# A hybrid decoder block on eight cores: attention masks as a minimum on VectorE, attention rounds spaced wider, final-norm rounds later in the down product

## What was changed

The second score matmul goes; the mask tiles hold 3e38 where a key is allowed and 0 where not, and VectorE takes the minimum of the exponentials and the mask in place, in a round of its own after the exponential (stage 1). The value product moves from stage 2 to 3, the division from 3 to 4, the square from 4 to 5, the normalising from 6 to 7, the transpose from 7 to 9; attention takes 17 rounds in place of 15, with cost 2.1 for the first eight and 1.0 for the others in place of 1.5 for all, and the span of the placement ends at 0.955 in place of 0.94. The final-norm rounds of the chunk before go from `dn` rounds 1, 5, ... 29 to rounds 15, 17, ... 29. ScalarE does a one-column exponential ahead of the attention and a one-column SiLU ahead of the up product.

```diff
 DB = [(0, 4), (4, 8), (8, 12), (12, 16), (16, 20), (20, 22)]
 NB = len(DB)
+ATT = 17
 A_KIND = ["q", "q", "q", "q", "k"] + ["xs", "gb", "gc"] * 4
 ROPE_AT = {4: 0, 7: 1, 10: 2, 13: 3, 16: 4}
...
     for t in range(23):
         yield ("win", t), 2.2
-    for t in range(15):
-        yield ("att", t), 1.5
+    for t in range(ATT):
+        yield ("att", t), 2.1 if t < 8 else 1.0
     for t in range(11):
         yield ("wo", t), 2.2
...
     for u in range(8 * NB + 2):
         yield ("dn", u), 1.05
-        if c > 0 and u % 4 == 1 and u < 32:
-            yield ("fin", u // 4), 0.0
+        if c > 0 and u % 2 == 1 and 15 <= u < 31:
+            yield ("fin", (u - 15) // 2), 0.0
 
 
 FFN_COST = sum(cost for _, cost in ffn_rounds(1))
 EARLY_TAB = [("tab", 0), ("tab", 1)]
-SPANS = [(("tab", "n1", "t1", "win"), 0.02, 0.63), (("att", "wo", "t2"), 0.66, 0.94)]
+SPANS = [(("tab", "n1", "t1", "win"), 0.02, 0.63), (("att", "wo", "t2"), 0.66, 0.955)]
 
 
...
             elif kind == "fin" and t < 4:
                 sq_at["fn", c, t] = len(sq_at) + 1
-            elif kind == "att" and t >= 5 and t % 2 == 1 and t <= 11:
-                sq_at["at", c, (t - 5) // 2] = len(sq_at) + 1
+            elif kind == "att" and t >= 6 and t % 2 == 0 and t <= 12:
+                sq_at["at", c, (t - 6) // 2] = len(sq_at) + 1
 
         def ring_loads(n, first, ring):
...
 
             uses = []
-            for t in range(15):
-                for stage, u in skewed(8, 8)[t]:
-                    if stage == 7 and u % 2 == 1:
+            for t in range(ATT):
+                for stage, u in skewed(8, 10)[t]:
+                    if stage == 9 and u % 2 == 1:
                         uses.append(("yt", u // 2))
                     elif stage == 0 and (c, u) != (0, 0):
...
                                                rhs=ones_b[:], start=cc == 0, stop=cc == 3)
                         ins.then_inc(pe_ss, 1)
-                    for stage, u in skewed(8, 8)[t]:
+                    for stage, u in skewed(8, 10)[t]:
                         qb, g = divmod(u, 2)
                         if stage == 0 and (c, u) != (0, 0):
...
                                          lhsT=kr[ksl][64 * kg:64 * kg + 64, kcol * 128:(kcol + 1) * 128],
                                          rhs=qr[64 * kg:64 * kg + 64, :, qb * 128:(qb + 1) * 128], start=True,
-                                         stop=False)
-                            for kg in range(2):
-                                e.matmul(ps[places[kg][0]][:, :], lhsT=ident_b[:], rhs=maskb[1 - kb][:],
-                                         start=False, stop=True).then_inc(pe_sc, 1)
-                        elif stage == 2:
-                            q.wait_ge(ac_exp, exps(c, 2 * qb + 2))
+                                         stop=True).then_inc(pe_sc, 1)
+                        elif stage == 3:
+                            q.wait_ge(dv_mk, exps(c, 2 * qb + 2))
                             if u < 2:
                                 q.wait_ge(dv_rcv, c + 1)
...
                                                    rhs=Vaug[vsl][:, vt, g, :], start=kb == kk[0], stop=kb == 1)
                             ins.then_inc(pe_pv, 1)
-                        elif stage == 7 and g == 1:
+                        elif stage == 9 and g == 1:
                             bank, before = att_bank(c, ("yt", qb))
                             q.wait_ge(dv_yn, 4 * c + qb + 1)
...
                         e.activation(out=ysq[cc], in_=yTc[:, cc, :], func=AF.Square).then_inc(ac_ysq, 1)
                 elif kind == "att":
-                    for stage, u in skewed(8, 8)[t]:
+                    if t == 0:
+                        e.activation(out=warm[:, 0:1], in_=halfpi[:, 0:1], func=AF.Exp)
+                    for stage, u in skewed(8, 10)[t]:
                         qb, g = divmod(u, 2)
                         if stage == 0 and (c, u) != (0, 0):
...
                                 e.activation(out=pT[qb % 2 * 4 + 2 * (u % 2) + kg], in_=ps[bank][:, :], func=AF.Exp,
                                              scale=0.125).then_inc(ac_exp, 1)
-                        elif stage == 4 and g == 1:
+                        elif stage == 5 and g == 1:
                             q.wait_ge(dv_ya, 8 * c + u + 1)
                             square("at", c, qb, yat[qb % 2][:], 512)
-                        elif stage == 7 and g == 1:
+                        elif stage == 9 and g == 1:
                             bank, _ = att_bank(c, ("yt", qb))
                             q.wait_ge(pe_yt, 4 * c + qb + 1)
...
                     square("n2", c, tt, xin[:, xs(c, tt), :], D)
                 elif kind == "up":
+                    if t == 0:
+                        e.activation(out=warm[:, 1:2], in_=halfpi[:, 0:1], func=AF.Silu)
                     if 1 <= t <= NJ:
                         j = t - 1
...
                 e.tensor_scalar(out=maskb[i_][:].rearrange("p (h q) -> p h q", h=4),
                                 in0=cst_f[:, 256 + i_ * 128:256 + (i_ + 1) * 128].unsqueeze(1).broadcast_to([128, 4, 128]),
-                                scalar1=-1.0, scalar2=30000.0, op0=ALU.add, op1=ALU.mult)
+                                scalar1=3.0e38, scalar2=None, op0=ALU.mult)
             e.memset(ones_b[:], 1.0)
             e.memset(halfpi[:], math.pi / 2)
...
                         e.tensor_scalar(out=ss["rc"][:, sK * 4:sK * 4 + 4], in0=ps[7][:, 0:4], scalar1=1.0 / 512,
                                         scalar2=EPS, op0=ALU.mult, op1=ALU.add).then_inc(dv_rcv, 1)
-                    for stage, u in skewed(8, 8)[t]:
+                    for stage, u in skewed(8, 10)[t]:
                         qb, g = divmod(u, 2)
-                        if stage == 3:
+                        if stage == 1 and (c, u) != (0, 0):
+                            for kg in range(2):
+                                q.wait_ge(ac_exp, exps(c, u) + kg + 1)
+                                p = pT[qb % 2 * 4 + 2 * (u % 2) + kg]
+                                e.tensor_tensor(out=p, in0=p, in1=maskb[1 - u % 2][:], op=ALU.min).then_inc(dv_mk, 1)
+                        elif stage == 4:
                             n = 8 * c + u
                             hs = slice(g * 4, (g + 1) * 4)
...
                                             in1=rec[:, hs].unsqueeze(2).broadcast_to([128, 4, 64]),
                                             op=ALU.mult).then_inc(dv_ya, 1)
-                        elif stage == 6 and g == 1:
+                        elif stage == 7 and g == 1:
                             i = sK * 4 + qb
                             q.wait_ge(gp_r["at"], 4 * c + qb + 1)
...
                         e.tensor_tensor(out=ry["rc"][:, sK * 4:sK * 4 + 4], in0=ss["rc"][:, sK * 4:sK * 4 + 4],
                                         in1=nhalf[:], op=ALU.pow).then_inc(gp_r["rc"], 1)
-                    if t >= 5 and t % 2 == 1 and t <= 11:
-                        root("at", c, (t - 5) // 2, 1.0 / 512)
+                    if t >= 6 and t % 2 == 0 and t <= 12:
+                        root("at", c, (t - 6) // 2, 1.0 / 512)
                 elif kind == "fin":
                     if t < 4:
```

More of the change, by code:

```diff
@@ L277, in build_nc @@
         halfpi = sb("halfpi", [128, 1])
+        warm = sb("warm", [128, 2])
         d_small = sem("d_small")
@@ L335, in build_nc @@
         dv_rcv = sem("dv_rcv")
+        dv_mk = sem("dv_mk")
         dv_den = sem("dv_den")
```

## What the kernel has to compute

```python
h = rms_norm(x, norm1_g) * (1.0 + sc1) + sh1
q, k, v, gb, gc, xs = split(h @ w_in + b_in)          # 512, 128, 128, 512, 512, 512 columns
q, k = rope(q, positions), rope(k, positions)
# sliding-window attention, in blocks of 128 queries against their own and the block before
diff = qi + BLOCK - kj
band = (diff >= 0) & (diff < WINDOW)
valid = band & ((blk > 0) | (kj >= BLOCK))
scores = where(valid, scores / 8, -1e30)
probs = softmax(concat([scores, sink]))[..., :-1]
y_attn = probs @ v
y_conv = gc * causal_dwconv3(gb * xs, conv_w)
y = concat([rms_norm(y_attn, g_a), rms_norm(y_conv, g_c)])
x = x + g1 * (y @ w_o)

h = rms_norm(x, norm2_g) * (1.0 + sc2) + sh2
gate, val = split(h @ w_up)
f = silu(causal_dwconv3(gate, ffn_conv_w, ffn_conv_b)) * val
x = x + g2 * (f @ w_down)
return rms_norm(x, final_norm_g)
```

## Baseline

| what | value |
| --- | --- |
| time, median of 3 runs | 3062.07 us (3061.97 to 3065.76) |
| time of the profiled execution | 3078.14 us |
| its span, slowest of 8 cores | 3076.6 us (3046.7 to 3076.6) |
| TensorE busy | 2866.9 us (93%), 15620 matmuls |
| VectorE busy | 1712.0 us (56%), 3595 instructions |
| ScalarE busy | 1352.9 us (44%), 2174 instructions |
| GpSimd busy | 384.8 us (13%), 788 instructions |
| chain of work that ended last | TensorE 82%, DMA 6%, issue 4%, ScalarE 3%, GpSimd 2%, VectorE 2% |
| mean granted TensorE clock, slowest core | 0.970 |

### Its profile

How to read it: one execution, slowest core, us unless ns; L and a number is a source line. 1 busy time by engine, 2 the same in 40 slices (tenths; PEclk the granted TensorE clock), 3 DMA queues, 4 the chain that set the end, 5 groups by cost and what they waited for, 6 DMA issues and landing times.

```text
span 3076.6 us, 50214 instructions; the slowest of 8 cores (3046.7 to 3076.6 us)
## 1 busy us (share of the span) xinstructions
PE 2866.9 (93%) x15620; PEld 1355.1 (44%) x15620; DVE 1712.0 (56%) x3595; ACT 1352.9 (44%) x2174; POOL 384.8 (13%) x788
## 2 busy tenths in 40 slices
PE   2558999999999999999999999999999999999997
PEld 1233444444444444444444444444444444444443
DVE  2535755556565655556565555656465565646553
ACT  3246433454435445443444444453444545344432
POOL 0011120201102020110202011020201002020101
PEclk9769879999999999999999999999999999999999
DMA  8968864454545555454554545454454545545344
GB/s 251 292 208 276 271 206 141 139 160 129 169 141 158 149 147 152 135 165 134 165 154 138 161 135 164 131 164 152 142 161 141 158 124 177 149 145 154 110 144 140
DMA packets 269683, 502.31 MB, mean 163 GB/s; under 512 B 21424, under 2 KB 130992, under 8 KB 268272
## 3 DMA queue, kind: packets, MB, share of 16 engines
q1 hardware_dynamic: 245456, 412.32, 45.6%
q0 software_dynamic: 23968, 86.78, 8.0%
HBM read 443.45 MB, written 55.57 MB: 162 GB/s over the span
## 4 chain that ended last, share of the span: by engine, by line
PE 82%; DMA 6%; issue 4%; ACT 3%; POOL 2%; DVE 2%; SPq 1%; ACTq 0%; DVEq 0%; POOLq 0%
PE ps L619 19%; PE ps L632 18%; PE ps L652 16%; PE ps L526 14%; PE ps L601 7%; DMA sb_fT<-ada_w 2%; DMA sb_xin<-w_up_l 2%; PE ps L564 2%; PE ps L503 2%; PE ps L559 1%; ACT sb_px L747 1%; POOL sb_ry_at L1060 1%; PE ps L577 1%; PE ps L536 1%; DMA sb_fT<-w_o 1%
## 5 line engine op out<-in xcount | busy, mean ns | idle before, releaser
L619 PE MATMUL ps<-sb_hTf,sb_wsu 128*128 128x512 bf16 x2816 | 673.3, 383 | 16.5 <-DVE sb_a1b L998 10.1
L652 PE MATMUL ps<-sb_wdn,sb_fT 128*128 128x512 bf16 x2816 | 677.9, 383 | 1.2 <-DMA sb_wdn<-wdn_bf 1.2
L632 PE MATMUL ps<-sb_hTf,sb_wsu 128*128 128x512 bf16 x2816 | 669.0, 382 | 0.0
L526 PE MATMUL ps<-sb_hTm,sb_wsi 128*128 128x512 bf16 x2176 | 503.7, 381 | 10.0 <-DMA sb_wsi<-ws_bf 3.7
L988 DVE SCALAR_TENSOR_TENSOR sb_a1b<-ps,sb_fcw,sb_a1b 128x511 f32<-128x511 f32 x352 | 263.3, 748 | 448.4 <-ACT sb_a1b L768 448.3
L632 PEld LDWEIGHTS ps<-sb_hTf,sb_wsu 128*128 128x128 bf16 x2816 | 277.2, 98 | 337.6 <-issue 18.8
L619 PEld LDWEIGHTS ps<-sb_hTf,sb_wsu 128*128 128x128 bf16 x2816 | 273.4, 99 | 337.4 <-issue 40.9
L652 PEld LDWEIGHTS ps<-sb_wdn,sb_fT 128*128 128x128 bf16 x2816 | 270.7, 98 | 307.9 <-issue 26.4
L768 ACT ACTIVATE sb_a1b<-ps,sb_fcb,sb_fcw 128x512 f32<-128x512 f32 x352 | 271.0, 770 | 210.4 <-PE ps L619 210.4
L667 ACT ACTIVATE sb_junk<-sb_xin 128x1024 bf16<-128x1024 f32 x192 | 202.4, 1054 | 348.0 <-DVE sb_xin L972 308.8
L526 PEld LDWEIGHTS ps<-sb_hTm,sb_wsi 128*128 128x128 bf16 x2176 | 213.3, 98 | 270.4 <-issue 20.5
(11 more groups left out here) (118 smaller groups left out, 2567.7 us busy)
## 6 DMA issues: line engine op xcount, KB each, us to landing
sb_wsu<-wup_bf SPq DMA_DIRECT2D x660, 256.0 KB, 3.0
sb_wdn<-wdn_bf SPq DMA_DIRECT2D x150, 512.0 KB, 4.0
sb_wsi<-ws_bf SPq DMA_DIRECT2D x135, 512.0 KB, 4.0
out<-sb_xin POOLq DMA_DIRECT2D x64, 512.0 KB, 3.8
sb_xin<-x POOLq DMA_DIRECT2D x52, 512.0 KB, 5.6
sb_xin<-w_up_l SPq DMA_DIRECT2D x22, 1024.0 KB, 9.9
sb_xin<-ada_w SPq DMA_DIRECT2D x12, 1024.0 KB, 12.4
sb_fT<-ada_w SPq DMA_DIRECT2D x12, 1024.0 KB, 14.3
```

Of the source, the lines that this page charges most:

```text
L526: ins = e.matmul(ps[bank][:, :], lhsT=wsi[piece % NWI][:, kc, a % 2 * 128:(a % 2 + 1) * 128], rhs=hTm[:, kc, :], start=kc == 0, stop=kc == 7)
L619: ins = e.matmul(ps[t % 2][:, :], lhsT=wsu[n % NWU][:, 0, kc, :], rhs=hTf[:, kc, :], start=kc == 0, stop=kc == 7)
L632: ins = e.matmul(ps[2 + j % 2][:, :], lhsT=wsu[n % NWU][:, 1, kc, :], rhs=hTf[:, kc, :], start=kc == 0, stop=kc == 7)
L652: ins = e.matmul(ps[tt][:, :], lhsT=fT[:, j, tt * 128:(tt + 1) * 128], rhs=wdn[w % NWD][:, j - DB[b][0], :], start=j == 0, stop=j == NJ - 1)
```

## A guess before measuring

The prediction took TensorE to bound the kernel where the change acts, so work removed there shortens the time nearly one for one. Sum: 3062 - 52 (mask matmuls) - 14 (idle time) + 3 (new waits) = 2999 us, range 2983 to 3018.

## Measured

Run time went down by 1.3%.

The kernel takes 3024.37 us (median; before 3063.91 us in the same comparison). The ratio is 0.987 with a 95% interval of 0.9848 to 0.9892: about 40 us less, where 63 us less were forecast, and above the forecast range of 2983 to 3018 us.

The account below looks back on a forecast made before the run.

Parts of the forecast that it names:

- The work removed: On TensorE, 240 of the 254 removed mask matmuls counted at 0.217 us each: 52 us less.
- The idle time to be won back: TensorE's attention waits, 43 us for the exponential and the normalised block: a third, 14 us, expected back.
- The new waits: Longer chain from score to value product, and two more rounds in the first chunk: 3 us added.
- The way to a slower end: VectorE's in-order queue: minima stall TensorE 5 us more in 15 chunks, 75 us, ending near 3071 us; chance slower 0.03.

## Review

### Why the prediction was wrong

The direction was right and the size was not: 63 us less were forecast (2999 us, range 2983 to 3018), about 40 were measured (3024.37 us, ratio 0.987), and the time ended above the range. The step that failed is the 14 us that the wider attention rounds were to win back from TensorE's idle time, with a second one, new waits put at 3 us, behind it. A "chunk" below is one of the 16 groups of 512 tokens; its figures are means over 13 steady chunks (the third to the fifteenth attention).

**The work removed: right in size.** The forecast counted 240 mask matmuls at 0.217 us, 52 us, and gave the first chunk's 14 nothing. The 0.217 us were nine tenths of a mean of 241 ns, and the nine tenths were a guess. TensorE's busy time in a steady chunk fell from 174.89 to 171.41 us, 3.48 us for 16 matmuls, 0.2175 us each. The Trainium skill (TensorE: Matmul & The Clock Gate, Wait — 56ns, not 53.3ns?) gives 215.7 ns from start to start for 512 columns at the higher clock level; the measured 0.2175 us agrees within one per cent. In the stretch up to the first chunk's down product the busy time fell by 6.4 us and the idle time rose by 9.2, so the first chunk's 14 brought nothing, as forecast. But the 16 of the second chunk, which the forecast counted, brought nothing either: that stretch rose by 2.6 us, its idle time from 9.9 to 19.0 us, with value products waiting 5.3 us once for the division on VectorE.

**The idle time to be won back: this is the step that failed.** The forecast took 43 us of waits in the attention (for the exponential, and for the normalised block) and a third of them, 14 us, as gain from the wider rounds. None came back: the waits for the exponential fell from 35.4 to 17.8 us, the transposes' wait for the normalised block rose from 7.6 to 25.6 us, and they sum to 43.4 us after the change. Two things were left out. First, the removed matmuls had themselves filled TensorE's waits. In the new rounds the scores waited 8.6 us for the exponential with the mask matmuls put back and the minimum gone, and 17.8 us with neither; in the old rounds, leaving both out raised the waits for the exponential from 35.4 to 50.6 us. Second, the forecast looked at the wider rounds only: nine of the 17 rounds became shorter (cost 1.0 in place of 1.5), and the chain from the divided block through square, root and scaling to the transpose, 3.5 us long, lies in them. With a cost of 1.5 for all 17 rounds the transposes waited 2.1 us, the scores 34.3 us, and the time stayed (3024.56 us). What is left is ScalarE's pace and that chain, and these two spacings only moved the wait between them.

**The new waits: much too small.** The forecast put 3 us. The second norm's transposes wait 18.3 us where it was 9.2: packed final-norm rounds make GpSimd stand waiting for an output store (54.5 us in 20 times, 2.6 us before) in front of the norm's last root. With the final norm back in its old places that wait was 9.0 us. Value products wait on VectorE for 21.8 us (16.5 for the minimum, almost all of it once in the first chunk, and 5.3 for the divided block) where it was 11.9 us. These waits are not the minimum's: with the minimum left out they were 14.2 and 7.0 us, on other results of VectorE. Together the two terms are 19 us. The forecast's sum with measured terms is 3062 - 52 - 0 + 19 = 3029 us; 3024 us was measured. By stretches of the traces (means of eight cores), the last 14 of the 16 attentions fell by 47.6 us, close to the 48.7 us of their 224 mask matmuls at 0.2175 us and with nothing of the 14 us on top, and the time up to and including the second attention rose by 5.4 us.

**The way to a slower end: half right.** The forecast saw it in minima that stall value products, with 3%. In the new rounds they cost nothing that can be told: with the minimum left out (so with no mask) the ratio was 0.9865 and a chunk 174.95 us, against 0.987 and 175.01 us. In the old rounds they do just that: with the minimum in place of the mask matmuls and nothing else changed (15 rounds, old final norm), the kernel took 3082.57 us, ratio 1.0045, with value products waiting 61.9 us for the minimum; with the minimum left out there as well, 3032.11 us. The forecast priced the two halves of the change as a sum; they are not one.

**The main cause.** The 40 us come from 254 fewer matmuls on the engine that bounds the kernel (3.48 us in each chunk's busy time), and they are kept because the new rounds and the moved final norm hold the extra idle time to 0.3 us a chunk (3.28 to 3.60) and the clock at its higher level. The minimum in place of the mask matmuls alone: +1.07 us in a chunk (178.17 to 179.24). The new rounds, final-norm places and table loads alone, with the mask matmuls still in: -0.85 us (177.32), 3061.85 us in all. Both: -3.16 us (175.01). The largest single part of the schedule that the runs isolate is the final norm's place: put back where it was, a chunk took 177.37 us and the kernel 3055.46 us, with the clock at its lower level once in nearly every chunk. How the rest is shared between the deeper pipeline, the number of rounds and the early table loads was not run apart, nor was the minimum in the old 15 rounds with the final norm moved alone.

### What to carry to other kernels

Work taken off the bounding engine in a stage where it works in step with a slower one can turn into waiting unless the stage's rounds are filled with other work of that engine; look at what the engine will wait for once its share of a round is shorter. When rounds are re-spaced, follow every chain that lies in the ones that get shorter, small operations on other engines included. And when a store is moved towards the load that reuses its buffer, look at which queue will stand waiting, and what is issued behind it.

### What the runs showed of the hardware

The granted clock fell in a stretch in which TensorE was never idle for long. With the minimum in place of the mask matmuls and nothing else changed, a window of 16 us with 13.14 us busy and gaps of 1.74 and 0.99 us has a clock of 0.89, and four matmuls took 1.89 us in place of 1.04; the full change, busy 14.87 us in the same stretch of its attention, stayed at 1.00, and so did the kernel before with 13.93 us busy and gaps of 1.64 and 0.38 us. With the minimum alone the fall came 10 to 11 times in 13 chunks on the mean core and cost 1.5 us a chunk, about half of what the idle time itself cost (3.1 us).

An instruction that issues a DMA on GpSimd and waits for another transfer holds up the small arithmetic behind it: in the full change it stood 54.5 us in 20 waits (before, 2.6 us in 2), and the second norm's transposes on TensorE waited 18.3 us where it was 9.2; with the final norm back in its old places the store waits were gone and the transposes waited 9.0 us.
